# Two transformer layers on one core: angles, sines, sigmoids and weight splits in another order on ScalarE and VectorE, and the merge's first tile around the last attention step

**Profile.** The page is one execution under the profiler, slowest core; times in us unless marked ns, Lnnn a source line. Parts: engine busy times, 40 slices in busy tenths (PEclk is TensorE's granted clock), DMA queues, the critical chain, the costliest instruction groups (busy, mean ns, idle before and its releaser), DMA issues.

```text
span 2083.0 us, 23924 instructions
## 1 busy us (share of the span) xinstructions
PE 1988.7 (95%) x9034; PEld 1603.8 (77%) x9034; DVE 1066.7 (51%) x1638; ACT 808.4 (39%) x1316; POOL 97.1 (5%) x116
## 2 busy tenths in 40 slices
PE   3999999997999999899999999989899999999998
PEld 3778777885887888677878787777778888888886
DVE  5685777455344433454444545555654453434455
ACT  4233455533331343333232323467652342322342
POOL 1040000002000000200000000000000100000010
PEclk9999999999999999999999999999999999999999
DMA  7742222121333332322222231211132233233231
GB/s 290 287 173 70 61 61 102 56 87 53 97 92 91 96 101 83 99 81 79 83 81 83 78 99 52 62 52 43 42 101 81 91 102 102 99 101 101 81 101 61
DMA packets 192896, 195.55 MB, mean 94 GB/s; under 512 B 8064, under 2 KB 169464, under 8 KB 189880
## 3 DMA queue, kind: packets, MB, share of 16 engines
q1 hardware_dynamic: 189344, 174.88, 27.1%
q0 software_dynamic: 3280, 19.67, 2.4%
q10 hardware_dynamic: 200, 0.06, 0.0%
HBM read 192.50 MB, written 2.10 MB: 93 GB/s over the span
## 4 chain that ended last, share of the span: by engine, by line
PE 86%; DVE 6%; ACT 5%; issue 2%; DMA 1%; SPq 0%; DVEq 0%; ACTq 0%
PE bank L716 46%; PE bank L793 5%; PE bank L909 4%; PE bank L779 4%; PE bank L1082 4%; PE bank L683 3%; PE bank L1311 3%; PE bank L964 2%; PE bank L1151 2%; PE bank L1059 2%; PE bank L893 1%; PE bank L859 1%; DVE w_lo L2113 1%; PE bank L1070 1%; PE bank L1098 1%
## 5 line engine op out<-in xcount | busy, mean ns | idle before, releaser
L1424 ACT ACTIVATE w_hi<-raw 128x2048 fp32r<-128x2048 f32 (+4 forms) x165 | 285.6, 1731 | 470.5 <-PE bank L716 317.3
L2113 DVE TENSOR_TENSOR w_lo<-raw,w_hi 128x2048 fp32r<-128x2048 f32 (+4 forms) x164 | 339.3, 2069 | 187.7 <-ACT w_hi L1424 185.1
L716 PE MATMUL bank<-h_hi,w_hi 128*128 128x512 f32 x944 | 372.8, 395 | 21.2 <-DVE h_lo L2508 14.6
L716 PE MATMUL bank<-h_lo,w_hi 128*128 128x512 f32 x944 | 370.1, 392 | 0.0
L716 PE MATMUL bank<-h_hi,w_lo 128*128 128x512 f32 x944 | 369.9, 392 | 0.0
L716 PEld LDWEIGHTS bank<-h_hi,w_hi 128*128 128x128 f32 x944 | 179.2, 190 | 62.8 <-issue 23.4
L716 PEld LDWEIGHTS bank<-h_lo,w_hi 128*128 128x128 f32 x944 | 179.1, 190 | 37.4 <-issue 0.5
L716 PEld LDWEIGHTS bank<-h_hi,w_lo 128*128 128x128 f32 x944 | 178.9, 190 | 37.4
L716 PE MATMUL bank<-u_hi,w_hi 128*128 128x512 f32 x256 | 99.6, 389 | 0.0
L716 PE MATMUL bank<-u_lo,w_hi 128*128 128x512 f32 x256 | 99.6, 389 | 0.0
L716 PE MATMUL bank<-u_hi,w_lo 128*128 128x512 f32 x256 | 99.6, 389 | 0.0
(11 more groups left out here) (467 smaller groups left out, 3837.8 us busy)
## 6 DMA issues: line engine op xcount, KB each, us to landing
raw<-in_w_in SPq DMA_DIRECT2D x49, 1024.0 KB
raw<-in_w_ff SPq DMA_DIRECT2D x44, 512.0 KB
raw<-in_w_up SPq DMA_DIRECT2D x16, 1024.0 KB
raw<-in_w_down SPq DMA_DIRECT2D x16, 1024.0 KB
raw<-in_w_o SPq DMA_DIRECT2D x8, 1024.0 KB
raw<-in_w_br SPq DMA_DIRECT2D x8, 1024.0 KB
raw<-in_w_in SPq DMA_DIRECT2D x13, 512.0 KB
raw<-in_w_ff SPq DMA_DIRECT2D x8, 768.0 KB
```

The source lines that it names most:

```text
L716: last = nc.tensor.matmul(dst, a, b, start=k == n == 0, stop=k == last_k and n == 2)
L1424: nc.scalar.activation(w_hi[:, slot, 0:width], raw[:, slot, 0:width], ACT.Copy).then_inc(hi_done, 1)
L2113: v.tensor_tensor(w_lo[:, slot, 0:width], raw[:, slot, 0:width], w_hi[:, slot, 0:width].bitcast(F32), ALU.subtract).then_inc(lo_done, 1)
```

**Old kernel.**

| what | value |
|---|---|
| median of three runs | 2085.04 us |
| the profiled execution's own time | 2085.16 us |
| span of the profiled execution | 2083.0 us |
| TensorE matmuls busy | 1988.7 us, 95% of the span |
| VectorE busy | 1066.7 us, 51% |
| ScalarE busy | 808.4 us, 39% |
| share of TensorE in the chain that ended last | 86% |
| granted TensorE clock, mean of the run | 0.989 |
| TensorE's wait for `w_lo` at 826.99 us, behind `sines(2)` | 1.35 us |
| one load of a ScalarE function table | 1.28 us |

**Computes.**

```python
# first layer, feed-forward (D_FF = 2816)
ff = (silu(h2 @ w_ff1) * (h2 @ w_ff3)) @ w_ff2
x = x + gate2 * ff

# second layer: the angles of rope, cos and sin, for retention and the latent part
ang = pos[:, :, None] * inv
cos, sin = jnp.cos(ang), jnp.sin(ang)

# second layer, latent attention and merge
q = rms_norm(cq) @ w_uq                      # 8 heads of 192
k_nope, v = split(rms_norm(ckv) @ w_ukv)     # 8 heads of 128 + 128
q, k = rms_norm(q), rms_norm(concat(k_nope, krope))   # rope on the last 64
mo = causal_softmax(q @ k.T * scale) @ v
a_mla = mo @ w_bm
mixed = sigmoid(gr) * a_ret + sigmoid(gm) * a_mla
x = x + mixed @ w_o
```

**Change tried.** In the feed-forward, VectorE computes the first angles inside the last pass of the ff2a ring, after its second split, instead of ahead of the ring; ScalarE computes `sines(2)` inside the last pass of the ff2b ring, after its first split, instead of ahead of that ring. In the latent attention, the sigmoids of the gates and their multiplications move to other steps, one-element Exp instructions (`exp_table`) are added behind the sigmoids and the square root, the weight splits of the third to fifth place in a group move to other steps (0, 2, 5, 7 or 0, 2, 4, 6 instead of 0, 3, 5, 7), and `k_turned(0, 0)` moves ahead of a split. The merge's first output tile goes to bank 7; six of its eight parts are issued around the last `turn_p` and `weigh`, and the rest and the second tile (bank 4) follow in `first_unit`. The later merge tiles use other banks.

```diff
--- before.py
+++ after.py
...
+        warm = sbuf("warm", [P, 16])
 
         SH1, SC1, GT1, SH2, SC2, GT2 = (modc[:, KD * n:KD * (n + 1)] for n in range(6))
 
@@ -343,6 +344,7 @@
 
             return 2 + 20 * j + {"q": (3, 6, 9, 14), "k": (11, 16, 18, 20)}[kind][t]
         GM_BANK = (2, 0, 1, 3)
+        SPLIT_STEPS = ((0, 2, 5, 7), (0, 2, 5, 7), (0, 2, 5, 7), (0, 2, 4, 6))
         kv_bank, q_bank = ((0, 1, 2, 3), (0, 1, 0, 1)), ((4, 5, 6, 0), (0, 1, 0, 1))
 
         block = ctx.enter_context(nc.Block())
@@ -1291,36 +1293,56 @@
                             turn_q(i + 1, 2)
                         if n == 7 and i < 3:
                             turn_k(i + 1, 0)
+
+                def first_tile(k0, k1):
+                    for k in range(k0, k1):
+                        pe.wait_ge(sem("heads_split"), k + 1)
+                        a_hi, a_lo = w_tile(U0["merge2"] % 2, k, 256, 0)
+                        for m, (a, b) in enumerate(((a_hi, mo_hi[:, k, :]), (a_hi, mo_lo[:, k, :]), (a_lo, mo_hi[:, k, :]))):
+                            nc.tensor.matmul(bank[7][:], a, b, start=k == m == 0, stop=False)
+
+                pe.wait_ge(lo_done, U0["merge2"] + 1)
+                first_tile(0, 3)
                 turn_p(31)
+                first_tile(3, 5)
                 weigh(31)
+                first_tile(5, 6)
 
             def merge2_mm():
                 mo = [(mo_hi[:, k, :], mo_lo[:, k, :]) for k in range(8)]
                 u = U0["merge2"]
 
-                def unit(u, at, xs, heads=False):
+                def first_unit():
+                    for n, dst in enumerate((7, 4)):
+                        for k in range(6 * (n == 0), KD):
+                            if n == 0:
+                                pe.wait_ge(sem("c_mo"), 25 + k)
+                            elif k == 0:
+                                pe.wait_ge(sem("c_exp"), 32)
+                            a_hi, a_lo = w_tile(u % 2, k, 256, P * n)
+                            for m, (a, b) in enumerate(((a_hi, mo[k][0]), (a_hi, mo[k][1]), (a_lo, mo[k][0]))):
+                                last = nc.tensor.matmul(bank[dst][:], a, b, start=n == 1 and k == m == 0, stop=k == KD - 1 and m == 2)
+                    last.then_inc(mm_done, 1)
+
+                def unit(u, banks, xs):
                     pe.wait_ge(lo_done, u + 1)
                     for k in range(KD):
-                        if heads and k < 6:
-                            pe.wait_ge(sem("heads_split"), k + 1)
-                        elif heads:
-                            pe.wait_ge(sem("c_mo"), 25 + k)
-                        for n in range(2):
+                        for n, at in enumerate(banks):
                             a_hi, a_lo = w_tile(u % 2, k, 256, P * n)
                             for m, (a, b) in enumerate(((a_hi, xs[k][0]), (a_hi, xs[k][1]), (a_lo, xs[k][0]))):
-                                last = nc.tensor.matmul(bank[at + n][:], a, b, start=k == m == 0, stop=k == KD - 1 and m == 2)
+                                last = nc.tensor.matmul(bank[at][:], a, b, start=k == m == 0, stop=k == KD - 1 and m == 2)
                     last.then_inc(mm_done, 1)
 
-                unit(u, 4, mo, True)
-                unit(u + 1, 6, mo)
+                first_unit()
+                unit(u + 1, (5, 6), mo)
                 pe.wait_ge(sem("gm_out"), 2)
-                unit(u + 2, 0, h)
+                unit(u + 2, (0, 1), h)
                 pe.wait_ge(sem("gm_out"), 4)
-                unit(u + 3, 2, mo)
+                unit(u + 3, (2, 3), mo)
                 pe.wait_ge(sem("mixed2"), 2)
-                unit(u + 4, 4, h)
+                unit(u + 4, (7, 4), h)
                 pe.wait_ge(sem("mixed2"), 4)
-                unit(u + 5, 6, mo)
+                unit(u + 5, (5, 6), mo)
 
             def out2():
                 m = [(m2_hi[:, k, :], m2_lo[:, k, :]) for k in range(KD)]
@@ -1749,18 +1771,17 @@
                                                  ).then_inc(sem("ff_hi_ready"), 1)
                     ring("ff1" + part, 2, epi)
                     at += n
-                    if part == "b":
-                        sines(2)
 
                     def down(i, u, nxt):
                         nxt(u, 1)
                         if part == "b" and isinstance(i, int):
+                            sines(2)
                             act.wait_ge(banks_free, u)
                             norm_squares(1, 0, KD - 2)
                         nxt(u, 2)
+                        if part == "a" and isinstance(i, int):
+                            sines(0)
                     ring("ff2" + part, 2, down)
-                    if part == "a":
-                        sines(0)
 
             def sines(at):
 
@@ -1895,6 +1916,9 @@
                     act.wait_ge(sem("gr_used"), max(2 * j + m - 1, 0))
                     act.wait_ge(mm_done, u_mla(("ga", "gb")[m], j) + 1)
                     nc.scalar.activation(nt[:, 4 + m, :], bank[2 + m][:], ACT.Sigmoid).then_inc(sem("gr_out"), 1)
+                def exp_table(c):
+                    nc.scalar.activation(warm[:, c:c + 1], eps[:], ACT.Exp)
+
                 def exp(s):
                     t, hh = divmod(s % 8, 2)
                     act.wait_ge(sem("c_max"), s + 1)
@@ -1931,12 +1955,12 @@
                 split(u_mla("gb", 0))
                 for t in range(QT):
                     projected(0, "q", t)
+                sigmoid(0, 0)
                 root(0)
                 for t in range(3):
                     q_turned(0, t)
                 split(u_mla("ga", 1))
-                sigmoid(0, 0)
-                sigmoid(0, 1)
+                exp_table(8)
 
                 for i in range(4):
                     for n in range(8):
@@ -1952,19 +1976,21 @@
                             q_turned(i, 3)
                         if 5 <= n <= 6 and i < 3:
                             q_turned(i + 1, n - 5)
-                        if n == 2 and i:
+                        if n == 1:
                             sigmoid(i, 1)
-                        if n == 2 and i < 3:
-                            sigmoid(i + 1, 0)
+                            if i < 3:
+                                sigmoid(i + 1, 0)
+                            exp_table(2 * i)
                         if i < 3 and 2 <= n <= 5:
                             projected(i + 1, "kv" if n < 4 else "q", (2 * n - 4) % 4)
                         if n == 6 and i < 3:
                             q_turned(i + 1, 2)
                             root(i + 1)
+                            exp_table(2 * i + 1)
                         if i == 3 and 1 <= n <= 6:
                             head_high(n - 1)
-                        if n in (0, 3, 5, 7):
-                            split(U0["mla"] + 4 * i + {0: 5, 3: 6, 5: 7, 7: 8}[n])
+                        if n in SPLIT_STEPS[i]:
+                            split(U0["mla"] + 4 * i + 5 + SPLIT_STEPS[i].index(n))
                 fetch(31)
                 high(30)
                 high(31)
@@ -2465,10 +2491,12 @@
                 rounded(6)
                 rounded(7)
 
-            def add_gated(i, u, nxt, gate, per_unit):
+            def add_gated(i, u, nxt, gate, per_unit, between=None):
 
                 for slot in range(2):
                     nxt(u, slot + 1)
+                    if slot and between:
+                        between()
                     dve.wait_ge(mm_done, u + slot + 1)
                     for n in range(per_unit):
                         f = ds(2 * per_unit * i + (per_unit * slot + n), 1)
@@ -2539,9 +2567,11 @@
                                             g_hi[:, ds(2 * i + slot, 1), :].bitcast(F32), ALU.subtract).then_inc(sem("hidden"), 1)
                     ring("ff1" + part, 2, epi, 2)
                     at += n
-                    if part == "a":
-                        angles(0)
-                    ring("ff2" + part, 2, lambda i, u, nxt: add_gated(i, u, nxt, GT2, 1))
+
+                    def down(i, u, nxt, part=part):
+                        early = part == "a" and isinstance(i, int)
+                        add_gated(i, u, nxt, GT2, 1, (lambda: angles(0)) if early else None)
+                    ring("ff2" + part, 2, down)
                     if part == "a":
                         angles(1)
 
@@ -2818,10 +2848,9 @@
                 dve.wait_ge(sem("x_copied"), 2)
                 k_scaled(0, 0)
                 k_scaled(0, 1)
+                k_turned(0, 0)
                 split(u_mla("ga", 1))
-                k_turned(0, 0)
                 gated(0, 0)
-                gated(0, 1)
 
                 for i in range(4):
                     for n in range(8):
@@ -2853,7 +2882,7 @@
                         if n == 7 and i < 3:
                             k_scaled(i + 1, 1)
                             k_turned(i + 1, 0)
-                        if n == 2 and i:
+                        if n == 2:
                             gated(i, 1)
```

(14 more changed lines are left out.)

**Forecast.** TensorE was taken to bound both stages, so only its ended waits save time: 5.5 + 2.7 + 3.9 + 4.7 = 16.8 us, of which 16 were taken, giving 2069 us, with a range of 2061 to 2078.

**Outcome.** About level: a run takes 0.44% less time than it did.

| | kernel before | changed kernel |
|---|---|---|
| median, 7 runs each | 2080.37 us (2079.99 to 2085.06) | 2074.27 us (2071.50 to 2077.16) |
| ratio | 1 | 0.9956 (95% interval 0.9946 to 0.9967) |
| profiled execution: own time / span | 2085.16 / 2083.0 us | 2071.50 / 2069.7 us |
| TensorE matmuls busy | 1988.7 us | 1985.4 us |
| VectorE / ScalarE busy | 1066.7 / 808.4 us | 1066.1 / 809.7 us |

A forecast was written before the change was run, and what follows sets the result against it.

The forecast's parts named there:

- start of ff2a (angles moved away): Feed-forward: angles held VectorE 6.4 us ahead of a `w_lo` TensorE awaited 3.62 us; with slow restart, 5.0 us gained.
- start of ff1b (two sets of angles in a row): After ff2a: 13 us of angles, then `w_lo` ready at 722.4 us, wanted at 720.8; new wait of 1.6 us.
- start of ff2b (sines moved away): Feed-forward: the sines cost 1.3 us, counted as gain.
- start of the attention (`k_turned` first): The 2.4 us `kr` wait stood behind a split; `k_turned` first gains 1.4 us, plus about 1.3 from the clock.
- groups 0 to 2 (q split and sigmoids earlier): Latent attention: TensorE waits 3.6 us for q weights and 3.6 for `kt`; earlier split and sigmoids gain 5.5 of 7.2.
- merge tile around the last step: Attention's end: nine merge matmuls fill the 2.5 us `mo_lo` wait; with some 1.4 us of low clock, 3.9 us together.
- the time falls only by waits of TensorE that end: Both stages: TensorE works nearly without a pause, so only its ended waits save time; 16.8 us summed, 16 taken.
- Three clock gains: Clock no longer falling: about 1.3 us at attention start, some 1.4 after `mo_lo`, and the same slow restart in feed-forward.
- The strongest counter-case: Back-to-back angles and earlier splits on VectorE: new waits, slow restart, 17 us, 2086 us; within 0.3% 0.09, slower 0.03.

The follow-up runs named there:

- run 226: Not a follow-up run: "run" is a verb here; steps between successive matmul starts in the changed kernel are 226, 229, 232 ns and so on in turn.

**Why the forecast had the mechanism and missed the size.**

The change ends waits of TensorE, for a gain of 15.1 us by the traces, new waits taken off, and gives 5.3 us back because a new tensor moves others by 64 bytes. That leaves 9.8 us, and the ratio measured 9.2. The timed runs agree on both parts less closely: 11.5 us for the first (interval 8.7 to 14.2) and 6.4 us for the second (4.2 to 8.7). With the result column of the one-element Exp put into unused space, so that no tensor moves, the changed kernel took 0.9945 of the time before; with that column as an allocation of its own, as the change has it, 0.9956; and the kernel before with nothing but this allocation took 1.0031. The forecast was 2069 us, 16 us below 2085; the measured time was 2074.27 us, inside the range of 2061 to 2078, and the direction was right. Part of that is luck of the start value. The 2085.04 us it began from were the median of three executions, and seven have a median of 2080.37 us. The same 16 us and the same range taken from there would have been 2064 us and 2056 to 2073, and the measured time outside. The gain itself was 9.2 us by the ratio, 6.1 by the medians, against 16.

Point by point, with the gain at each place from the matmul starts of the two traces without moved tensors:

| place | forecast | traces |
|---|---|---|
| start of ff2a (angles moved away) | 5.0 | 5.3 |
| start of ff1b (two sets of angles in a row) | -1.6 | -1.5 |
| start of ff2b (sines moved away) | 1.3 | 1.6 |
| end of ff2b | 0 | -1.1 |
| start of the attention (`k_turned` first) | 2.7 | 2.8 |
| groups 0 to 2 (q split and sigmoids earlier) | 5.5 | 6.3 |
| last group, step 2 | 0 | -2.8 |
| merge tile around the last step | 3.9 | 4.5 |
| matmuls that read moved tensors | 0 | -5.3 |

1. That the time falls only by waits of TensorE that end: this held for every wait named, and the parts alone bear it out (feed-forward alone 3.7 us, attention and merge alone 8.3 us). At the named places the forecast counted 16.8 us and the traces show 15.1. It is also the step that failed, since it takes the pace of the matmuls between the waits as given, and that pace changed: a term of 5.3 us that the forecast put at nothing. The new tensor of 16 columns stands ahead of `nt`, `g_hi`, `yr_hi`, `u_hi` and `mo_hi`, so all of them start 64 bytes further on, and successive matmuls that read them start 229.0 ns apart on average instead of 226.7.

2. The last attention group was not looked at by itself. For groups 0 to 2 the sigmoids with their table loads fit into step 1, where ScalarE has time. In the last group the same step also holds two copies, `head_high(0)` and the one for the previous step's result, and VectorE waits for both ahead of `k_turned`. The changed kernel's timelines show the chain, ScalarE first, then VectorE, then TensorE:

```profile
1501.43 1.28 ACT L1918 ACT_TABLE_LOAD   x1
1502.72 0.60 ACT L1918 ACTIVATE nt<-bank 128x512 f32<-128x512 f32 x1
1503.34 1.28 ACT L1920 ACT_TABLE_LOAD   x1
1504.63 0.20 ACT L1920 ACTIVATE warm<-eps 128x1 f32<-128x1 f32 x1
1504.74 0.61 ACT L1949 ACTIVATE mo_hi<-mo_raw 128x512 fp32r<-128x512 f32 x1
```

```profile
1505.39 0.69 DVE L2829 TENSOR_TENSOR mo_lo<-mo_raw,mo_hi 128x512 fp32r<-128x512 f32 x1 [3.45 <-ACT mo_hi L1949]
...
1506.53 0.28 DVE L2806 COPY kr<-bank 128x128 f32<-128x128 f32 x1
```

```profile
1506.96 0.52 PE L1214 MATMUL bank<-ident,kt 128*128 128x128 f32 x3 [2.70 <-DVE kr L2806]
```

The sigmoid and its loads take 3.3 us (1501.43 to 1504.74), VectorE idles 3.45 us for the copy, and TensorE 2.70 us. Moving one of the two copies ahead left 2.26 us of this wait. Putting the last group's sigmoid back into step 2 took it away, which shows the cause; but two later waits (1.4 and 0.8 us, for results of VectorE) came in its place, and the starts were no earlier behind them. So undoing the move of this sigmoid does not win the 2.8 us back. For one load the Trainium skill (ScalarE: Activation LUTs, What ACT_TABLE_LOAD costs) gives 1283 ns, and the trace agrees with 1.28 us. Its 2.66 us for a whole switch, with a drain, is not what these rows show: the sigmoid starts 1.29 us after its load does.

3. Moving the sines into ff2b's last pass was counted as 1.3 us of gain and nothing lost. The traces gain 1.6 us there and lose 1.1 at the end of the same ring, where TensorE waits longer for the squares of the norm from ScalarE, first before and then in the changed kernel:

```profile
876.35 1.98 PE L1015 MATMUL bank<-nt,ones 128*128 128x512 f32 x4 [0.65 <-ACT nt L1719]
869.21 1.99 PE L1017 MATMUL bank<-nt,ones 128*128 128x512 f32 x4 [1.62 <-ACT nt L1741]
```

With no tensor moved, and with the feed-forward part alone, this wait is 1.73 us. So that edit is worth half a microsecond. The forecast of the new wait at ff1b was right in size but short of a term: 13 us of angles and 2.3 us of `w_lo` from 706.2 us on end at 721.5 us, and not at 722.4 as it had it; an addition of 0.75 us between the two sets of angles, which it did not name, makes up most of the rest.

4. Three clock gains were counted behind ended waits (1.4, 1.3 and 1.4 us). Two of them stand in all eight traces: behind the start of ff2a and behind the last attention step, each of the three kernels without that part of the change has a stretch of low clock (0.57 to 0.66 over 4 or 5 us), and none of the five with it has one. The third, at the start of the attention, does not. Two kernels whose instructions are the same up to this place, with the same waits of 1.1 and 0.8 us just before, ran the same four microseconds so, first the change without moved tensors, then the same with the last sigmoid put back:

```profile
1361.00:1365.00 4.00, 4.00 (x23) 3.36 (x22) 2.53 (x10) 2.68 (x7) 0.00 (x0) 1.00 0.40 145
```

```profile
1361.00:1365.00 4.00, 3.89 (x13) 2.97 (x12) 2.75 (x11) 2.72 (x8) 0.00 (x0) 0.57 0.44 147
```

The granted clock was at its upper level (2.4 GHz) in the first and mostly at its lower one (1.2 GHz) in the second. The second fell 1.5 us behind by it and had caught up by 1380 us: the first had three more waits there, 1.3 us together, and the second none. So this stretch cost nothing in the end. The table's gains sum to 15.1 us without its last line, and the timed ratio without moved tensors says 11.5 (8.7 to 14.2). What makes the difference stays open. The spread of the executions is large enough: two kernels that differ from this one by an edit in the last group alone, worth 0.4 us and nothing in the starts, both measured a ratio of 0.9923, 16 us below the kernel before.

5. The strongest counter-case, VectorE held up by the earlier splits and the angles in a row, took the shape of one wait of 1.07 us at ff1b and no low clock behind it; it did not reach 17 us. In the attention groups four waits for `kr` of up to 0.8 us each (2.9 us together) stay; before, there were as many, 4.4 us together. The one new wait there is that of point 2.

What stays open: why these 64 bytes matter to TensorE's reads, and which other offsets would do the same. Only this one was tried. Nor is every tensor that moved read more slowly: the matmuls that read `u_lo`, moved as far as `u_hi`, took 388 ns against 389 before.

**What to carry to other kernels.**

A new small tensor is not free where it moves others: allocate it last, or in unused columns, and set the step between successive matmul starts of both traces side by side before crediting a change of order. The same starts are a better measure of a few microseconds than two medians: here an edit that moved them by 0.4 us came with a median 5.5 us lower. When an instruction moves to an earlier step of a loop, check the loop's last pass on its own, since other work may stand in that step there. A wait that ends is worth its length only if no later wait takes its place; the clock that may recover behind it should be counted as a chance and not as a sure term.

**What was unexpected of the hardware.**

Moving the operands by 64 bytes per partition, with no instruction changed, made 128x512 single-precision matmuls start 229.0 ns apart on average instead of 226.7 in the MLP's second halves, at a granted clock of 1.00 and without a wait, and cost the whole kernel 0.31% (0.20% to 0.42%). The slowdown is uneven within such a stretch: in the changed kernel the steps run 226, 229, 232 ns and so on in turn. It shows in the median time of the records as well: 394 ns and 392 ns for the two passes that read `u_hi`, against 389 ns for both before. The third pass reads `u_lo`, which moved by the same 64 bytes, and took 388 ns after and 389 before.

A wait does not settle by its length whether the clock falls behind it: 1.1 and 0.8 us in close succession were followed by 1.00 in one run and by 0.57 in another, with the same instructions up to there.
